# Scale and bias of two normalisations moved behind the transposes, the residual on TensorE, and a reordered front

**Trace summary.** One profiled execution on the slowest core, in us unless ns is written; L12 is line 12 of the kernel. 1 busy time (PEld: TensorE's weight loads), 2 busy tenths in 40 slices (PEclk: granted clock), 3 DMA queues, 4 the chain that ended last, 5 costly groups with the idle time before them and its releaser, 6 DMA issues.

```text
span 1077.0 us, 12210 instructions
## 1 busy us (share of the span) xinstructions
PE 1030.8 (96%) x5132; PEld 453.2 (42%) x5132; DVE 254.4 (24%) x548; ACT 151.1 (14%) x276; POOL 7.4 (1%) x18
## 2 busy tenths in 40 slices
PE   8999999999999999999999699999999999989995
PEld 6897673333333333333333563333333333333331
DVE  4657751111111111111111641111111111101114
ACT  4746421000000000000001230000000000000001
POOL 1000000000000000000000000000000000000000
PEclk9999999999999999999999899999999999999998
DMA  9858798999999999999999999999999999999994
GB/s 344 291 176 325 287 383 324 415 438 433 431 427 429 433 430 434 433 429 429 431 431 424 428 414 431 431 438 430 428 428 429 432 434 433 430 429 428 425 422 183
DMA packets 24955, 432.10 MB, mean 401 GB/s; under 512 B 3549, under 2 KB 3949, under 8 KB 7104
## 3 DMA queue, kind: packets, MB, share of 16 engines
q1 hardware_dynamic: 23184, 427.95, 93.8%
q0 software_dynamic: 1712, 3.29, 1.4%
HBM read 429.13 MB, written 2.10 MB: 400 GB/s over the span
## 4 chain that ended last, share of the span: by engine, by line
PE 73%; DMA 18%; DVE 5%; ACT 2%; issue 2%; SPq 0%; DVEq 0%
PE bank L910 50%; DMA ring<-w_gate_dram 13%; PE bank L597 4%; PE bank L924 4%; PE bank L890 4%; DMA ring<-w_up_dram 4%; PE bank L615 2%; PE bank L617 2%; PE bank L616 2%; DMA ring<-w_in_units_dram 1%; DVE slot_r L1278 1%; PE bank L1037 1%; PE bank L955 1%; DVE small L1465 1%; DVE x_sb L1473 1%
## 5 line engine op out<-in xcount | busy, mean ns | idle before, releaser
L910 PE MATMUL bank<-ring,arena 128*64 128x512 f32 x2048 | 456.3, 598 | 12.3 <-DMA ring<-w_gate_dram 9.6
L910 PEld LDWEIGHTS bank<-ring,arena 128*64 128x64 f32 x2048 | 145.8, 137 | 311.8 <-issue 305.2
L910 PE MATMUL bank<-ring,xT 128*64 128x512 f32 x1024 | 226.8, 595 | 0.3 <-DMA ring<-w_down_dram 0.3
L1581 DVE TENSOR_TENSOR xT<-xT,bank 128x512 f32<-128x512 f32 x32 | 22.0, 687 | 466.9 <-PE bank L910 466.9
L910 PEld LDWEIGHTS bank<-ring,xT 128*64 128x64 f32 x1024 | 71.1, 137 | 133.3 <-issue 127.4
L1233 ACT ACTIVATE xT<-bank 128x512 f32<-128x512 f32 x32 | 19.1, 597 | 479.4 <-PE bank L910 479.4
L1587 DVE COPY xT<-bank 128x512 f32<-128x512 f32 x32 | 22.1, 691 | 213.8 <-PE bank L910 213.8
L924 PE MATMUL bank<-xT 64*128 64x512 f32 x256 | 63.6, 615 | 1.8 <-DVE xT L1587 1.8
L890 PE MATMUL bank<-x_sb,arena 128*64 128x512 f32 x272 | 64.3, 593 | 0.0
L1054 ACT ACTIVATE arena<-bank 128x512 f32<-128x512 f32 (+1 forms) x38 | 21.4, 562 | 270.2 <-PE bank L890 267.5
L924 PEld LDWEIGHTS bank<-xT 64*128 64x128 f32 x256 | 22.0, 186 | 44.6 <-DVE xT L1587 23.8
(11 more groups left out here) (189 smaller groups left out, 600.8 us busy)
## 6 DMA issues: line engine op xcount, KB each, us to landing
ring<-w_gate_dram SPq DMA_DIRECT2D x27, 4096.0 KB, 33.3
ring<-w_up_dram SPq DMA_DIRECT2D x27, 4096.0 KB, 36.1
ring<-w_down_dram SPq DMA_DIRECT2D x27, 4096.0 KB, 34.6
ring<-w_gate_dram SPq DMA_DIRECT2D x6, 2048.0 KB, 12.0
ring<-w_up_dram SPq DMA_DIRECT2D x6, 2048.0 KB, 14.2
ring<-w_down_dram SPq DMA_DIRECT2D x6, 2048.0 KB, 12.6
ring<-w_in_units_dram SPq DMA_DIRECT2D x11, 1024.0 KB, 21.5
ring<-w_gate_dram SPq DMA_DIRECT2D x8, 1024.0 KB, 28.1
```

What stands on the lines that cost most here:

```text
L910: last = mm(dst[SLOTS * h:SLOTS * (h + 1), :], lhs[:, k % 4, SLOTS * (k // 4):SLOTS * (k // 4 + 1)], fours(weight, h) if columns else weig ...
L1581: v.tensor_tensor(hidden, silu_g, bank[5][:, :], ALU.mult).then_inc(h_ready, 1)
```

**Starting point.**

| | before |
|---|---|
| device time, median of 3 | 1082.78 us |
| the profiled execution: time, span | 1078.87 us, 1077.0 us |
| TensorE matmul busy, share of the span | 1030.8 us, 96% |
| VectorE, ScalarE busy | 254.4 us, 151.1 us |
| DMA moved, mean rate over the span | 432.10 MB, 401 GB/s |
| 200 to 500 us: DMA share, GB/s | 1.00, 430 |
| 620 to 640 us: DMA share, GB/s | 1.00, 429 |
| first expert matmul of layer 0 | 163.44 us |
| first expert matmul of layer 1 | 636.83 us |
| mean granted TensorE clock | 0.987 of full speed |

**Task.**

```python
for layer in range(2):
    mix = gla_and_diff_attention(x) if layer == 0 else pool_mixer(x)
    x = layer_norm(ALPHA * x + mix, ln_g[layer, 0], ln_b[layer, 0])
    ffn = grouped_moe(x, ...)      # router, best group, top 2 of 16 experts, SwiGLU
    x = layer_norm(ALPHA * x + ffn, ln_g[layer, 1], ln_b[layer, 1])

def layer_norm(x, g, b):
    mu, var = mean(x), mean((x - mu) ** 2)
    return (x - mu) * rsqrt(var + LN_EPS) * g + b

def grouped_moe(x, w_router, router_bias, w_gate, w_up, w_down):
    aff = sigmoid(x @ w_router)    # then two experts of the best group, gates normalised
    for e in range(16):
        h = silu(x @ w_gate[e]) * (x @ w_up[e])
        y = y + gates[:, e:e + 1] * (h @ w_down[e])
```

**Change tried.** Four things. (1) In front of the two routers, the normalisation makes only (x - mean) * rstd, one half tile on VectorE and one on ScalarE; the learned scale and bias are applied per partition in the copies behind the transposes, to `xT` and to the gathered, transposed rows `xgT`. They come as 32 columns by a small DMA for each layer, and the broadcast rows of before (a load for layer 0; for layer 1 two rows, four matmuls and four copies) are gone. (2) The residual goes into PSUM by 16 matmuls of `xT` against the identity, without ALPHA; the gates are divided by ALPHA and the epsilon of the next normalisation by ALPHA squared. (3) The router's steps stand in another order, with other counts of filler matmuls. (4) At the front the two gate-logit matmuls stand around projection 1, the bias-row matmul stands behind the first half of unit pair 2 and 3, and ScalarE copies projection 1 ahead of the log decays. The order on VectorE at the front stays.

```diff
@@ loads
-                elif slot == SLOT_NORM0:
-                    sp.wait_ge(x_ready, NT)
...
-            pool.wait_ge(gla_o_psum, NT)
-            for n, a in enumerate(("ln_g", "ln_b")):
-                pool.dma_start(norm_par[0][:, n, :], A[a][0, 0].partition_broadcast(P)).then_inc(norm_in[0], 16)
+            pool.wait_ge(p_ready, NT * DIFF_HEADS)
+            pool.dma_start(columns, A["norm_columns"][0]).then_inc(columns_in, 16)
+            pool.wait_ge(x_ready, 2 * NT)
+            pool.dma_start(columns, A["norm_columns"][1]).then_inc(columns_in, 16)
@@ TensorE, front
+            def gate_logits(t):
+                mm(bank[4 + t][:, :], gate_lrT[:, P * t:P * (t + 1)], gate_w, start=True, stop=True).then_inc(logit_psum, 1)
+
+            gate_logits(0)
             project(1)
...
-            for t in range(NT):
-                mm(bank[4 + t][:, :], gate_lrT[:, P * t:P * (t + 1)], gate_w, start=True, stop=True).then_inc(logit_psum, 1)
+            gate_logits(1)
+            project_wide(2, 0)
 
             pe.wait_ge(rel_in_s, 32)
             mm(bank[7][0:4, :], rel_in, bucket_sb, start=True, stop=True).then_inc(bias_row_psum, 1)
-            project_wide(2, 0)
@@ TensorE, router
-                keep_busy(bank[6], 9)
+                keep_busy(bank[6], 3)
...
+                def residual(t):
+                    for k in range(KD):
+                        mm(acc[t][k // 4][:, P * (k % 4):P * (k % 4 + 1)], xT[:, k, P * t:P * (t + 1)], ident,
+                           start=k % 4 == 0, stop=k % 4 == 3, skip_group_check=True)
 
-                transpose_tile(0, (x_ready, 2 * NT * layer + 1))
-                keep_busy(bank[6], 3)
-                pe.wait_ge(T_act, 2 + 5 * layer)
-                partial_logits(0)
-                keep_busy(bank[6], 4)
-                transpose_tile(1, (x_ready, 2 * NT * layer + 2))
+                transpose_tile(0, layer)
+                keep_busy(bank[6], 12)
+                transpose_tile(1, layer)
+                keep_busy(bank[0], 6)
+                for t in range(NT):
+                    pe.wait_ge(T_act, 4 * layer + t + 1)
+                    pe.wait_ge(T_dve, 4 * layer + t + 1)
+                    partial_logits(t)
+                pe.wait_ge(parts_ready, layer + 1)
                 fold_logits(0)
...
                 fold_logits(1).then_inc(logits_psum, 1)
-                keep_busy(bank[6], 18)
+                for t in range(NT):
+                    residual(t)
@@ ScalarE, front
+            copy_projection(1)
             for t in range(NT):
                 act.wait_ge(logit_psum, t + 1)
                 fn(log_a[:, t, :], bank[4 + t][:, :], ACT.Abs).then_inc(act_step, 1)
...
-            copy_projection(1)
@@ ScalarE, router
+            def copy_transposed(layer, t):
+                act.wait_ge(columns_in, 16 * (layer + 1))
+                act.wait_ge(T_psum, 4 * layer + 2 * t + 1)
+                for k in range(4):
+                    last = fn(xT[:, k, P * t:P * (t + 1)], bank[4 + 2 * t][:, P * k:P * (k + 1)], ACT.Identity,
+                              scale=chunk_scale[:, k:k + 1], bias=chunk_bias[:, k:k + 1])
+                last.then_inc(T_act, 1)
...
+            def first_half(layer, t):
+                act.wait_ge(shift_ready, NT * layer + t + 1)
+                fn(x_sb[:, t, 0:HALF], acc[t][0][:, :], ACT.Identity, scale=ln_rstd[:, t:t + 1], bias=mean_shift[:, t:t + 1]).then_inc(half_ready, 1)
...
-                deviations(2 * layer, (0,))
-                copy_transposed(1 + layer, (0, 1))
-                deviations(2 * layer, (1,))
+                for t in range(NT):
+                    deviations(2 * layer, (t,))
+                    first_half(layer, t)
                 act.wait_ge(ln_sd, NT * (2 * layer + 1))
-                fn(sq_junk[:, 0:1], eps_rms, ACT.Sigmoid)
-                copy_parts(NT * layer)
-                copy_transposed(1 + layer, (2,))
-                copy_parts(NT * layer + 1)
+                fn(sumsq[:, 0, 0:1], eps_rms, ACT.Sigmoid)
+                for t in range(NT):
+                    copy_transposed(layer, t)
+                act.wait_ge(parts_psum, NT * (layer + 1))
+                copy(parts.rearrange("p t n -> p (t n)"), bank[5][:, 0:NT * P]).then_inc(parts_ready, 1)
...
-                for t in range(NT):
-                    seed_residual(t, NT * (2 * layer + 1))
@@ VectorE
+            def standardize(layer, ready):
+                i = 2 * layer
+                for t in range(NT):
+                    dve.wait_ge(mixed, ready + t)
+                    for h in range(2):
+                        last = v.bn_stats(bn[:, t, 6 * h:6 * h + 6], acc[t][h][:, :])
+                    step(last)
+                    v.bn_aggr(mean_var[:, t, :], bn[:, t, :]).then_inc(var_ready, 1)
+                    dve.wait_ge(var_ready, NT * i + t + 1)
+                    dve.wait_ge(ln_sd, NT * i + t + 1)
+                    step(v.reciprocal(ln_rstd[:, t:t + 1], ln_rstd[:, t:t + 1]))
+                    v.scalar_tensor_tensor(mean_shift[:, t:t + 1], mean_var[:, t, 0:1], -1.0, ln_rstd[:, t:t + 1], ALU.mult, ALU.mult).then_inc(shift_ready, 1)
+                    v.tensor_scalar(x_sb[:, t, HALF:D], acc[t][1][:, :], mean_var[:, t, 0:1], ln_rstd[:, t:t + 1],
+                                    ALU.subtract, ALU.mult).then_inc(x_ready, 1)
+                for t in range(NT):
+                    copy_transposed(layer, t)
...
             def copy_gathered_transposed(m):
                 dve.wait_ge(xgT_psum, m + 1)
-                v.tensor_copy(xgT.rearrange("p j n -> p (j n)"), bank[7][:, :]).then_inc(xgT_ready, 1)
+                blocks = xgT.rearrange("p j (h n) -> p (j h) n", h=2)
+                step(v.tensor_tensor(blocks, bank[7][:, :].rearrange("p (b n) -> p b n", n=SLOTS), bc(row_scale, 2, SLOTS), ALU.mult))
+                v.tensor_tensor(blocks, blocks, bc(row_bias, 2, SLOTS), ALU.add).then_inc(xgT_ready, 1)
```

More of the change, by code:

```diff
@@ L66 @@
 HIGH_SLOT, LOW_SLOT = (22, 16, 17), 21
-SLOT_TABLES, SLOT_NORM0 = 19, 23
+SLOT_TABLES, SLOT_FREE = 19, 23
 POOL_UNITS = 2
-SLOT_WINDOWS, SLOT_W_POOL, SLOT_NORM1, SLOT_NORM2 = 0, 1, 2, 3
+SLOT_WINDOWS, SLOT_W_POOL, SLOT_NORM1 = 0, 1, 2
 BETWEEN_LOADS = (1, 1, 0, 0)
 SLOT_NORM3 = 4
-NORM_SLOT = (SLOT_NORM0, SLOT_NORM1, SLOT_NORM2, SLOT_NORM3)
+NORM_SLOT = {1: SLOT_NORM1, 3: SLOT_NORM3}
 FIRST_SLOT = (0, MATRIX_UNITS)
@@ L224, in router_columns, with norm_columns @@
     return a
+def norm_columns(*vectors):
+    by_chunk = [v.reshape(KD, P).T for v in vectors]
+    by_row = [v.reshape(P, 2, 4).transpose(0, 2, 1).reshape(P, KD) for v in vectors]
+    return np.ascontiguousarray(np.concatenate(by_chunk + by_row, 1))
 def laid_out(inputs):
@@ L253, in laid_out @@
         "router_columns": router_columns(inputs["w_router"]),
+        "norm_columns": np.stack([norm_columns(np.asarray(inputs["ln_g"])[layer, 0], np.asarray(inputs["ln_b"])[layer, 0]) for layer in range(DEPTH)]),
     }
@@ L288, in build @@
         x_sb = sb("x_sb", [P, NT, D])
-        norm_par = [ring[:, slot, :].rearrange("p (b n) -> p b n", b=2) for slot in NORM_SLOT]
-        norm_rows = ring[:, SLOT_NORM2, 0:D]
+        norm_par = {i: ring[:, slot, :].rearrange("p (b n) -> p b n", b=2) for i, slot in NORM_SLOT.items()}
         small = sb("small", [P, SMALL])
@@ L302, in build @@
         router_b = cut(NE)
-        lam_sum, lam, eps_ln, eps_rms = cut(2), cut(1), cut(1), cut(1)
+        lam_sum, lam, eps_ln, eps_moe, eps_rms = cut(2), cut(1), cut(1), cut(1), cut(1)
+        columns = cut(4 * KD)
+        neg_max, exp_sum = columns[:, 0:16], columns[:, 16:32]
+        chunk_scale, chunk_bias, row_scale, row_bias = (columns[:, KD * i:KD * (i + 1)] for i in range(4))
+        mean_shift = lam_sum
         decay = cut(16).rearrange("p (i c) -> p i c", i=4)
@@ L306, in build @@
         rstd_h = cut(16).rearrange("p (t h) -> p t h", t=NT)
-        neg_max, exp_sum, inv_sum = cut(16), cut(16), cut(16)
+        inv_sum = cut(16)
         bn = cut(24).rearrange("p (t s) -> p t s", t=NT)
@@ L396, in build @@
         row_out, bias_in, norms_in = sem("row_out"), sem("bias_in"), sem("norms_in")
-        norm_in, scale_in = [sem(f"norm{i}_in") for i in range(4)], sem("scale_in")
-        rows_in, spread_psum, spread_ready = sem("rows_in"), sem("spread_psum"), sem("spread_ready")
+        norm_in, scale_in = {i: sem(f"norm{i}_in") for i in NORM_SLOT}, sem("scale_in")
+        columns_in, shift_ready, half_ready = sem("columns_in"), sem("shift_ready"), sem("half_ready")
         y_out = sem("y_out")
@@ L512, in after_mixer @@
                     sp.wait_ge(s_ready, NT * DIFF_HEADS)
-                elif slot != SLOT_UNUSED:
+                elif slot not in (SLOT_UNUSED, SLOT_FREE):
                     sp.wait_ge(gla_o_psum, NT)
@@ L533, in _ @@
             sp.wait_ge(unit_used, more0 * TURN_UNITS + moe_used(0, last_of_slot(0, MATRIX_UNITS - 1)))
-            for at, a in enumerate(("ln_g", "ln_b")):
```

(86 more changed lines are left out.)

**Forecast.** The DMA engines were taken to bound the expert stage, so the first expert's start moves the end; router about zero and front 1.75 us or more gave about +2 us: 1084.8 us, range 1081.0 to 1087.5.

**Effect.** Change in run time: +0.22%.

The changed kernel takes 1083.47 us (median of 20 runs, 1082.2 to 1085.84), the kernel before 1081.04 us in its 20 runs beside them. The ratio is 1.0022, 95% interval [1.0016, 1.0028]: 2.4 us slower, less than 0.3%. That of the changed kernel took 1082.20 us, 1.3 us under its median, and that of the kernel before 1078.87 us, 2.2 us under its own. So the two traces lie 3.3 us apart where the medians lie 2.4 us apart.

The account below looks back on a forecast made before the run.

Parts of the forecast that it names:

- What bounds the kernel: Expert stage: DMA engines set the time; the first expert's start moves the end one for one, second layer's router worth nothing.
- The front: Front: bias row near 31.4 us, VectorE's low part ends near 35.7, TensorE's next unit starts 1.75 us later.
- the wait: Front: TensorE's next unit waits for VectorE's low part until near 35.7 us, 1.75 us later than before.
- The clock: Front, TensorE: the delay is more than 1.75 us if the idle 3.8 us lowers the clock; no size given.
- The stretch of low clock of before: Front, TensorE: the stretch at clock 0.50 behind the light matmuls probably goes, so the 24 matmuls run faster.
- All behind it hangs on TensorE: Behind the front: everything after the delayed unit depends on TensorE, so about +2 us is expected.
- The router: First router: about 0.8 us kept of x whole 2.9 us sooner, about 0.75 us lost on gathered rows; sum about zero.
- The first term: First router: x whole about 2.9 us sooner, of which ScalarE's table load and eight scaled copies keep about 0.8 us.
- The residual on TensorE: First router: the residual's matmuls, about 3.8 us, hide under the routing arithmetic.
- The sum: Whole kernel: router about zero, TensorE's unit at the front 1.75 us later or more, together about +2 us.

**Why the prediction was right.**

**Main cause.** The bias-row matmul was moved behind 24 projection matmuls, and it started at 29.97 us in place of 24.95. VectorE waits for it ahead of the log decays and of the weights' low parts, which TensorE's next unit needs. That unit (half of the projection pair 2 and 3) started at 35.22 us in place of 33.98, behind 3.65 us of idle time, and its matmuls then ran at a low clock. With the bias-row matmul alone put back to its old place, the changed kernel took 1081.26 us, ratio 1.0004 [0.9994, 1.0015] to the kernel before; with the reordered front alone on the kernel before, the time was 1083.63 us, ratio 1.0023 [1.0014, 1.0032], the whole of the measured 1.0022. How the 2.4 us divide between the later start and the low clock is not settled: the trace gives 1.24 and 1.6 us, while fillers in the idle time, which left the later start and took away the low clock, gave back 2.1 us.

**What bounds the kernel.** The prediction said that the DMA engines set the time once the experts run, so that the first expert's start moves the end one for one and the second layer's router is worth nothing. The profiled executions of all seven kernels bear it out (us):

| kernel | first expert, layer 0 | first expert, layer 1 | time | time less first start |
|---|---|---|---|---|
| before | 163.44 | 636.83 | 1078.87 | 915.43 |
| changed | 166.36 | 639.01 | 1082.20 | 915.84 |
| reordered front alone, on the kernel before | 168.75 | 640.82 | 1084.49 | 915.74 |
| router parts alone, with the front of before | 163.53 | 633.02 | 1079.21 | 915.68 |
| changed, VectorE copies the bias row later | 168.46 | 639.35 | 1084.39 | 915.93 |
| changed, fillers in TensorE's idle time | 165.35 | 634.97 | 1080.88 | 915.53 |
| changed, bias-row matmul put back | 164.35 | 636.33 | 1079.81 | 915.46 |

The last column stays within 0.5 us. The kernel before must be read with care in this table: its trace is 2.2 us under its median, that of the fillers 0.5 us, so the 2.0 us between these two rows are 0.1 us between the medians. With the router parts alone, layer 1's first expert came 3.8 us earlier than in the kernel before, and the time was 0.3 us longer: the transfers never paused there (share 1.00 from 620 to 640 us in the kernel before, 1.01 with the router parts alone).

**The front.** Forecast was a low part ready near 35.7 us and TensorE's next unit 1.75 us later than before. The unit started at 35.22 us, 1.24 us later than its 33.98. The forecast read the old start as 33.95. The wait was 0.5 us too large, mostly since the bias-row matmul began at 29.97 and not near 30.4.

**The clock.** The prediction named a lower clock behind the idle time as a possible extra and gave it no price of its own. It came: the granted clock in the windows from 36 to 38 and from 38 to 40 us was 0.51 and 0.64, where the kernel before has 1.00, and the delay grew from 1.24 us to 2.83 us by the end of that unit (42.39 us against 39.56), so by 1.6 us. With fillers in the idle time the low stretch was gone and the kernel took 1081.36 us, ratio 1.0002 [0.9993, 1.0011]. The matmuls of 512 columns start 0.43 us apart at the lower level (1.2 GHz) and 0.227 us apart on average at the upper (2.4 GHz). The Trainium skill, "TensorE: Matmul & The Clock Gate", section "Wait — 56ns, not 53.3ns?", has 426.7 ns at 1.2 GHz and 215.7 ns at 2.4 GHz from start to start for back-to-back matmuls of that width; the trace agrees at the lower level and is some 5% over at the upper. The stretch of low clock of before, at 26 to 29 us behind the two gate-logit matmuls and the bias-row matmul in a row, went as forecast. It stayed away (1.00 from 26 to 30 us) when the bias-row matmul alone was put back, so moving one gate-logit matmul was enough. The gain did not reach the end, because TensorE then waited for VectorE.

**All behind it hangs on TensorE.** That held: 2.83 us at the end of the unit were 2.69 us at the first statistics of the mixer's sum (143.31 us against 140.62).

**The router.** Forecast was about zero: x whole about 2.9 us sooner, of which ScalarE's table load and scaled copies leave some 0.8 us ahead of the logits, 0.75 us lost in the second pass over the gathered rows. Measured were 2.8 us (x whole 6.1 us after the first statistics, against 8.9), 0.49 us gained (12.59 us from the first statistics to the routing, against 13.08) and 0.73 us lost (1.56 us against 0.83). The first term was mis-sized: ScalarE's eight short scaled copies, which had no size of their own in the forecast, took 2.89 us, 0.36 us each, and TensorE's logits matmuls waited for them. With the router's parts alone on the front of before the kernel took 1081.41 us, ratio 0.9995 [0.9983, 1.0007]. The residual on TensorE, 3.82 us, hid under the routing as forecast: it ended at 159.20 us, ahead of the next matmul that waits for the routing at 159.59.

**The sum.** Forecast +2 us, measured +2.4 us. Two errors stood against each other: the wait was 0.5 us smaller, and the clock, for which at most 0.25 us stood in the sum, brought 1.6 us in the trace. That the total came so near is in part luck. The forecast time of 1084.8 us was 1.3 us over the measured 1083.47, because it stood on three runs of the kernel before with a median of 1082.78 us, where 20 runs gave 1081.04.

**What to carry to other kernels.**

Before an operation is moved on one engine, look for who waits for it in order on another. VectorE's log decays here had nothing to do with the bias row, but stood behind its copy. The Trainium skill, "PSUM — Partial Sum Buffer", section "Engine vs sequencer instructions", says that the queues of ScalarE, VectorE and GpSimd are strict first in, first out; by that rule a wait delays all that is behind it, and the traces agree (7.22 us of idle time on VectorE, and ScalarE's logarithm done at 30.9 us while the log decays began at 31.70).

A short operation can have a long tail of transfers. With VectorE's copy of the bias row moved behind one low part, the front was as fast as in the kernel before, and the kernel still took 1083.25 us. In its trace the softmax waited 4.88 us for the table made from that row, 60 us further on. A faster front can also start the next loads earlier, and they then share the DMA engines with such a late transfer.

Where transfers bound the rest, find the last place at which they pause. Time saved ahead of it counts in full, and time saved behind it (3.8 us in layer 1) counts for nothing.

**What the runs showed of the hardware that was not expected.**

Idle times of TensorE of 2.08 us (bias row copied later) and 2.83 us (bias-row matmul put back) left the clock at 1.00. With the changed kernel and with the reordered front alone, 3.65 us of idle time were followed by a low stretch, some 3.5 us long in the first and over 6 us in the second (from 36 to between 39 and 40 us, and from between 35 and 36 to past 42 us). So what the same idle time costs differed between executions.

A transfer of 768 KB that gathers the bias table was issued at 83.03 us and landed near 95.5 us in the kernel that copies the bias row later, 12.5 us after its issue; in the changed kernel, issued at 80.63 us, it took 6.4 us. In the first, two loads of the gate matrix (2 MB each) were issued from 83.56 us on, half a microsecond behind it, and took 13.6 us each by the median; the DMA engines' share was 0.99 from 87 to 91 us and 1.05 from 91 to 95.5 us. In the changed kernel the same loads were issued from 86.28 us on, when the table had all but landed, and took 10.1 us. That sharing the engines with these loads doubled the transfer's time fits both traces, and no run tested it alone.
